# Feed-forward buffers in PSUM, late values beside the last pair's tiles, and mixer B's queries projected between its units

**Profile.** The page is one execution under the profiler, slowest core; times in us unless marked ns, Lnnn a source line. Parts: engine busy times, 40 slices in busy tenths (PEclk is TensorE's granted clock), DMA queues, the critical chain, the costliest instruction groups (busy, mean ns, idle before and its releaser), DMA issues.

```text
span 955.5 us, 17436 instructions; the slowest of 8 cores (950.2 to 955.5 us)
## 1 busy us (share of the span) xinstructions
PE 894.4 (94%) x6837; PEld 821.0 (86%) x6837; DVE 475.7 (50%) x1195; ACT 386.5 (40%) x899; POOL 284.9 (30%) x158
## 2 busy tenths in 40 slices
PE   2899999999999999998988999898999989999999
PEld 2799988888878998886777998888999967999998
DVE  1650345444552104454336899999621567344520
ACT  3731545455455115554334433434442357233310
POOL 1511432223233104220024576767894000000000
PEclk9999999999999999998557999999999989999999
DMA  6930763213134206210027345555673980588830
GB/s 180 252 86 19 188 125 93 76 49 99 53 102 128 70 1 184 70 57 15 1 77 213 96 148 157 152 159 151 171 225 126 321 290 2 177 261 292 290 118 15
DMA packets 41051, 126.33 MB, mean 132 GB/s; under 512 B 5463, under 2 KB 13297, under 8 KB 39466
## 3 DMA queue, kind: packets, MB, share of 16 engines
q1 hardware_dynamic: 39338, 113.56, 39.1%
q10 hardware_dynamic: 1536, 11.13, 4.5%
q0 software_dynamic: 96, 0.52, 0.3%
HBM read 121.16 MB, written 15.69 MB: 143 GB/s over the span
## 4 chain that ended last, share of the span: by engine, by line
PE 71%; DVE 15%; issue 7%; ACT 4%; DMA 2%; POOL 1%; SPq 0%; DVEq 0%; ACTq 0%; POOLq 0%
PE ps L604 11%; PE ps L606 10%; PE ps L605 10%; PE ps L1506 8%; PE ps L1065 8%; PE ps L1124 4%; PE ps L1530 4%; PE ps L1028 4%; DVE arena L1564 3%; DVE arena L1559 2%; DVE arena L1562 2%; DVE arena L1566 2%; DVE arena L637 2%; PE ps L1775 2%; PE ps L1838 2%
## 5 line engine op out<-in xcount | busy, mean ns | idle before, releaser
L604 PE MATMUL ps<-xh,w_hi 128*128 128x260 f32 (+3 forms) x720 | 213.5, 296 | 9.3 <-issue 7.5
L606 PE MATMUL ps<-xh,w_lo 128*128 128x260 f32 (+3 forms) x720 | 204.5, 284 | 0.0
L605 PE MATMUL ps<-xl,w_hi 128*128 128x260 f32 (+3 forms) x720 | 204.4, 284 | 0.0
L599 POOL TENSOR_TENSOR w_lo<-w_raw,w_hi 128x1024 fp32r<-128x1024 f32 x52 | 129.2, 2493 | 245.6 <-ACT w_hi L595 245.6
L604 PEld LDWEIGHTS ps<-xh,w_hi 128*128 128x128 f32 x720 | 136.8, 190 | 15.4 <-issue 12.5
L605 PEld LDWEIGHTS ps<-xl,w_hi 128*128 128x128 f32 x720 | 137.1, 190 | 0.8
L606 PEld LDWEIGHTS ps<-xh,w_lo 128*128 128x128 f32 x720 | 136.6, 190 | 0.0
L599 POOL TENSOR_TENSOR w_more<-arena,w_more 128x1024 fp32r<-128x1024 f32 x26 | 64.3, 2485 | 28.5 <-ACT w_more L595 28.5
L1310 POOL TENSOR_TENSOR arena<-arena,rope 128x260 f32<-128x260 f32 (+2 forms) x48 | 39.1, 815 | 100.4 <-ACT arena L1163 100.0
L604 PE MATMUL ps<-xh,w_more 128*128 128x260 f32 (+1 forms) x224 | 64.4, 287 | 4.8 <-issue 4.8
L1227 DVE TENSOR_TENSOR arena<-ps,rope 128x260 f32<-128x260 f32 (+2 forms) x48 | 19.9, 414 | 95.9 <-PE ps L1028 95.8
(11 more groups left out here) (216 smaller groups left out, 1994.0 us busy)
## 6 DMA issues: line engine op xcount, KB each, us to landing
w_raw<-in_weights SPq DMA_DIRECT2D x73, 512.0 KB, 4.6
late_f<-in_weights SPq DMA_DIRECT2D x64, 512.0 KB, 5.6
arena<-in_weights SPq DMA_DIRECT2D x51, 512.0 KB, 4.6
out_cache<-in_cache ACTq DMA_DIRECT2D x23, 356.0 KB, 4.3
arena<-in_x SPq DMA_DIRECT2D x4, 512.0 KB, 9.1
out_v_a<-arena SPq DMA_DIRECT2D x2, 1024.0 KB
out_cache<-in_cache ACTq DMA_DIRECT2D x7, 292.0 KB, 4.2
arena<-in_cache SPq DMA_DIRECT2D x24, 64.0 KB, 3.2
```

The source lines that it names most:

```text
L599: eng.tensor_tensor(ring_lo[a_slot(u)], raw(u), ring_hi[a_slot(u)].bitcast(F32), ALU.subtract).then_inc(w_lo_dve if lo_on_dve(u) else w_lo ...
L604: pe.matmul(out, w[0], x[0], start=first, stop=False)
L605: pe.matmul(out, w[0], x[1], start=False, stop=False)
L606: return pe.matmul(out, w[1], x[0], start=False, stop=last)
```

**Old kernel.**

| | us |
|---|---|
| time, median of 3 runs (lowest to highest) | 955.03 (954.66 to 955.62) |
| the profiled execution's own time | 957.29 |
| its span, slowest core (core 3) | 955.5 |
| spans of the 8 cores | 950.2 to 955.5 |
| TensorE matmul busy | 894.4 (94%) |
| VectorE busy | 475.7 (50%) |
| ScalarE busy | 386.5 (40%) |
| GpSimd busy | 284.9 (30%) |

**Task.**

```python
# layer 0, mixer A: three groups of (window, dilation), 8 heads of 64
for g, (window, dil) in enumerate(((128, 1), (512, 4), (2048, 16))):
    q = rope(rms_norm(qkv[:, :, 0, g], q_g[g]), pos)
    k = rope(rms_norm(qkv[:, :, 1, g], k_g[g]), pos)
    v = qkv[:, :, 2, g]
    ...
o = jnp.einsum('gnthd,gnth->nthd', outs, softmax(lses over g))   # merged by denominators
h = h + o.reshape(n, T, 512) @ w_out

# both layers: feed-forward with a causal depthwise conv of width 3
u = rms_norm(h, g) @ w_up                                        # 1024 -> 2 * 2816
uc = jnp.concatenate([conv_state, u], axis=1)
c = sum((conv_w[j] * uc[:, j:j + T] for j in range(3)), conv_b)
gate, val = jnp.split(c, 2, axis=-1)
h = h + (jax.nn.silu(gate) * val) @ w_down                       # 2816 -> 1024

# layer 1, mixer B: 16 query heads, 2 shared K/V heads, window 128, sinks
q = rope(rms_norm(hn @ b_w_q, q_norm_g), pos)
o = attention(q, k_sh, v_sh, window=128)
o = o * sigmoid(lse - sinks)
h = h + o.reshape(n, T, 1024) @ b_w_out
```

**Modification.** Three parts. First, the second block of values is projected after pair 3's queries and keys, its 17 tiles between the last pair's attention tiles; pair 2's and pair 3's products of values and shares and all four output copies move behind or between them, the last pair gets its own buffers for shares and cached values and its own output bank, and the weight ring has 8 slots instead of 6 in mixer A. Second, in layer 0's feed-forward the SiLU result and the gated product live in one PSUM bank each instead of two SBUF buffers each; norm 3's squares, scaled values and reciprocal live in PSUM; the saved conv state enters the last column by one `tensor_scalar` that reads PSUM and not by a separate add; its taps are summed ahead, during the output projection. Third, in mixer B only the first three query projections stand ahead of the attention units; the other six pieces are projected between units into one bank, and the units' outputs use one bank instead of two.

```diff
-PARTS = (("v", 0), ("kq", 0), ("kq", 1), ("kq", 2), ("v", 1), ("kq", 3))
+PARTS = (("v", 0), ("kq", 0), ("kq", 1), ("kq", 2), ("kq", 3), ("v", 1))
...
+    def values_with_pair(blk, p):
+        for n, t in enumerate(LATE_VALUES):
+            order.append(("ev", "v", blk, t))
...
+            if n < 8:
+                order.append(("sx",) + tile(p, n))
+            if n >= 8 and (n - 8) % 3 < 2:
+                order.append(("pv", p - 1 + (n - 8) % 3, TILES[(n - 8) // 3]))
+            order.extend(turn(p, n - 2))
+            order.extend(scale(p, n - 1))
+            order.extend(score(p, n))
+            if n + 2 < NVAL:
+                product_step(("v", blk), n + 2)
+            order.extend(score_cached(p, n))
...
+        order.append(("vst", blk))
+        order.extend(("pv", x, TILES[3]) for x in (p - 1, p))
+        order.extend(("os", x) for x in range(PAIRS))
...
-    pair_with_next(1, ("v", 1))
+    pair_with_next(1, ("kq", 3))
     pieces_end(2)
-    values(1, ("kq", 3))
-    pair_with_next(2, ("end", 0))
+    pair_with_next(2, ("v", 1))
     pieces_end(3)
-    pair_alone(3)
-    order.append(("os", PAIRS - 1))
+    enable(v_unit(1, 1) + 1)
+    values_with_pair(1, 3)
```

```diff
-        n_sq0, n_sq1, n_sum, n_rinv, n_xf_buf, tails, st_sum, late = carve(
+        st_temp, n_sum, n_xf_buf, tails, st_sum, late = carve(
...
+            squares = (0, 1) if no == 4 else (E_BANK, RAW_BANK)
             return Norm(no, n, lambda k: h[:, k, off:NQ],
-                        ((n_sq0[:, 0:n], n_sq1[:, 0:n]), n_sum[:, 0:n], n_rinv[:, 0:n], lambda k: xf[:, k, :]),
+                        ([ps[:, b, 0:n] for b in squares], n_sum[:, 0:n], ps[:, BX, 0:n],
+                         lambda k: ps[:, (E_BANK, RAW_BANK, 3)[k % 3], 0:n]),
...
+                if l == 0:
+                    self.e, self.raw = [ps[:, E_BANK, 0:self.m]] * 2, ps[:, RAW_BANK, 0:self.m]
...
-                v.tensor_scalar(to, u[:, 2:n], w[2], w[3], ALU.mult, ALU.add).then_inc(conv_step, 1)
+                v.tensor_scalar(to[:, 0:m - 1], u[:, 2:n - 1], w[2], w[3], ALU.mult, ALU.add).then_inc(conv_step, 1)
+                v.tensor_scalar(to[:, m - 1:m], u[:, n - 1:n], w[2], st_sum[:, l, ch:ch + 1], ALU.mult, ALU.add)
...
-            v.tensor_tensor(to[:, m - 1:m], to[:, m - 1:m], st_sum[:, l, ch:ch + 1], ALU.add)
+            if l:
+                v.tensor_tensor(to[:, m - 1:m], to[:, m - 1:m], st_sum[:, l, ch:ch + 1], ALU.add)
...
-            if c >= 2 and z.l == 0:
-                v.wait_ge(f_hi_ready, z.chunks + c - 1)
-            to = z.f[:, c, :] if z.l else z.raw[c % 2]
+            if c and z.l == 0:
+                v.wait_ge(f_hi_ready, z.chunks + c)
+                v.wait_ge(f_lo_ready, z.chunks + c)
+            to = z.f[:, c, :] if z.l else z.raw
             v.tensor_tensor(to, z.val[c % 2], z.e[c % 2], ALU.mult).then_inc(f_raw, 1)
```

```diff
         def mixer_b_order():
...
-            for t in range(1, KC + 1):
-                order.append(("ev", t))
-                order += [("main", t + 1)] * (t < KC) + [("s1", t)]
...
-            for s in range(2, UNITS_B):
-                order += tile(s)
-            for s in range(UNITS_B, UNITS_B + 3):
-                order += tile(s)
+            for s in range(UNITS_B + 3):
+                c, tau = divmod(s, NTAU)
+                t, more = c + 2 + (tau > 0), []
+                if t <= KC:
+                    order += [("aux", t)] if tau == 0 else [("main", t)] * (tau == 1)
+                    more = [(("rt", "ev", "s1")[tau], t)]
+                order += tile(s) + more
...
-                    if u >= 2:
-                        pe.wait_ge(b_oh, u - 1)
-                    else:
-                        pe.wait_ge(b_ln, KC + u)
+                    if u:
+                        pe.wait_ge(b_oh, u)
...
-                    o = ps[:, (BO, SSQ)[u % 2], 0:BROWS]
+                    o = ps[:, BO, 0:BROWS]
```

More of the change, by code:

```diff
@@ L201 @@
 V_SMALL = NVAL
+LATE_VALUES = [0, 1, 2, 3, 4] + [i + r for r in range(4) for i in (5, 9, 13)]
 BLOCK_PAIRS = 2
@@ L267, in used @@
         later = [x for x in range(u + 1, U_FFN0) if a_slot(x) == a_slot(u)]
-        if a_slot(u) < 3 and later:
+        if later:
             enable(later[0])
@@ L272, in product_step @@
         kind, x = phase
[L273 to L280, removed]
+        if kind == "v" and n < NVAL:
+            order.append(("v", x, (FIRST_VALUES, LATE_VALUES)[x][n]))
+            order.extend(("small", x, g) for g, at in enumerate(((6, 12, 14), (2, 5, 6))[x]) if n == at)
         elif kind == "kq" and n < NPIECE:
@@ L316, in first_values @@
         order.append(("sev", 0))
[L318 to L326, removed]
-            else:
-                product_step(following, t + 2 - NVAL)
-        order.append(("sev", blk))
+        order.append(("vst", 0))
     def piece_begins(p, i):
@@ L397, in pair_with_next @@
                 order.append(("ckl", p + 1))
-            if n in (8, 9) and following == ("v", 1):
-                enable(v_unit(1, 1) + n - 8)
+            if n == 8 and following == ("v", 1):
+                enable(v_unit(1, 1))
         order.append(("kc", p + 1))
[L401 to L415, removed]
+        if following != ("v", 1):
+            order.append(("cvl", p + 1))
     product_step(("v", 0), 0)
@@ L670, in norm_scale @@
                     v.wait_ge(n_live, 1)
+            if k >= 3 and z.no == 3:
+                v.wait_ge(n_lo, z.first_out + k - 2)
             v.tensor_tensor(z.xf(k), z.of(k), z.r, ALU.mult).then_inc(n_xf, 1)
@@ L890, in build, with out_bank, outs_before @@
         PRODUCTS = [s for s in ORDER if s[0] in ("main", "v")]
+        PVS = [s for s in ORDER if s[0] == "pv"]
+        def out_bank(p):
+            return SSQ if p == LAST else BO
+        def outs_before(bank, steps):
+            return max([n + 1 for n, s in enumerate(x for x in steps if x[0] == "pv") if out_bank(s[1]) == bank], default=0)
         def nth(steps, step):
@@ L1176, in mixer_a_act @@
                     act.wait_ge(proj_full, job + 1)
-                    if blk and t == 0:
+                    if blk and t == LATE_VALUES[0]:
                         act.wait_ge(pv_done, 4 * BLOCK_PAIRS * blk)
@@ L1209, in mixer_a_act @@
                         ins = act.copy(o_a[rows, p, :].rearrange("p (j r) -> p r j", r=4)[:, RES[step[2]], :],
-                                       ps[rows, BO, at:at + NR])
+                                       ps[rows, out_bank(p), at:at + NR])
                     ins.then_inc(o_out, 1)
@@ L1407, in __init__ @@
                 bufs = carve(late, *[NQ] * 8)
-                self.gate, self.val, self.e, self.raw = [[b[:, 0:self.m] for b in bufs[2 * i:2 * i + 2]] for i in range(4)]
+                self.gate, self.val, self.e = [[b[:, 0:self.m] for b in bufs[2 * i:2 * i + 2]] for i in range(3)]
+                if l == 0:
+                    self.e, self.raw = [ps[:, E_BANK, 0:self.m]] * 2, ps[:, RAW_BANK, 0:self.m]
                 self.chunks = FC * l
@@ L1462, in sum_behind, with state_taps_dve @@
                 norm_sum(v, z, n)
+        def state_taps_dve(v):
+            v.wait_ge(late_in, 16 * 3)
+            for l in range(2):
+                s0, s1_ = st_sum[:, l, :], st_temp[:, 2 * FC * l:2 * FC * (l + 1)]
+                v.tensor_tensor(s0, st[:, l, 0, :], cw[:, l, 0, :], ALU.mult).then_inc(st_step, 1)
+                v.tensor_tensor(s1_, st[:, l, 1, :], cw[:, l, 1, :], ALU.mult).then_inc(st_step, 1)
+                v.wait_ge(st_step, 3 * l + 2)
+                v.tensor_tensor(s0, s0, s1_, ALU.add).then_inc(st_step, 1)
+            v.wait_ge(st_step, 6)
+            v.tensor_tensor(st_sum[:, 0, :], st_sum[:, 0, :], cw[:, 0, 3, :], ALU.add).then_inc(st_step, 1)
         def aout_dve(v):
@@ L1528, in ffn_pe @@
                     pe.wait_ge(f_raw if z.l else f_lo_ready, z.chunks + c + 1)
+                elif n in (2, 3) and c == 0 and z.l == 0:
+                    pe.wait_ge(f_raw if n == 2 else f_lo_ready, FC)
+                out = ps[:, DOWN_BANKS[n % 4], 0:z.m]
                 if z.l:
-                    mm = pe.matmul(ps[:, 4 + n % 4, 0:z.m], late_w(u)[:, b, :], z.f[:, c, :], start=c == 0, stop=c == FC - 1)
+                    mm = pe.matmul(out, late_w(u)[:, b, :], z.f[:, c, :], start=c == 0, stop=c == FC - 1)
                 else:
-                    mm = product(pe, ps[:, 4 + n % 4, 0:z.m], [x[:, b, :] for x in w_parts(u, P)],
+                    mm = product(pe, out, [x[:, b, :] for x in w_parts(u, P)],
                                  [x[:, c, :] for x in z.f], c == 0, c == FC - 1)
@@ L1624, in silu_act @@
             act.wait_ge(conv_done, z.ups + 2 * c + 1)
-            if c >= 2:
-                act.wait_ge(f_raw, z.chunks + c - 1)
+            back = 2 if z.l else 1
+            if c >= back:
+                act.wait_ge(f_raw, z.chunks + c + 1 - back)
             act.activation(z.e[c % 2], z.gate[c % 2], ACT.Silu).then_inc(e_ready, 1)
```

(11 more changed lines are left out.)

174 lines of the change are left out of this document (113 added, 61 removed).

**Forecast.** The prediction counted what TensorE loses where it is not running at its rate, with VectorE setting the feed-forward's pace. Sum: 25 - 1.5 + 3 + 16 + 4 = 46 us, so 908 us, range 894 to 928.

**After the run.** New time over old: 0.9616, so faster.

The changed kernel takes 918.64 us (median of 4 runs: 917.25, 918.52, 918.76 and 1020.01 us) against 954.85 us for the kernel before. The ratio, without the longest run, is 0.9616, with a 95% interval from 0.9597 to 0.9635. The profiled execution took 918.52 us, its span is 916.7 us.

The account below looks back on a forecast made before the run.

Parts of the forecast that it names:

- mixer B: Mixer B, 770 to 810 us: TensorE loses 4 us idle and about 3 us of clock; filling with projections gives 4 us.
- the other three: Last pair's attention, 25 us less 1.5 us for late output copies; the norm after it, 3 us; layer 0's feed-forward, 16 us.
- the last pair's attention: Last pair, 440 to 510 us: about 25 us lost to clock, 6 us to waiting; late values bring 25 of 31 back.
- the norm: Norm after the last pair, 510 to 530 us: PSUM homes and moved state taps give 3 us, limited by three buffers.
- the feed-forward: Layer 0's feed-forward: VectorE falls from 6.5 to near 4 us per chunk, TensorE then sets the pace; 16 us gained.
- copying all outputs at the end: End of the last pair's attention: copying the outputs of all pairs there costs 1 to 2 us, 1.5 in the sum.
- GpSimd's share: Layer 0's feed-forward: GpSimd's part of the limit, taken off 15% of about 140 us to leave 16 us.
- The add's share: Layer 0's feed-forward: the 1.4 us in the 1.8 + 1.4 = 3.2 us that VectorE was to save per chunk.
- The feared chain through single PSUM buffers: Feed-forward chunks and mixer B units: single instead of double PSUM buffers chain ScalarE and VectorE; part of the near-960 us case.
- the price of a single output bank: Mixer B: one output bank instead of two takes back some of the 4 us from filling; no separate size given.
- The prediction's strongest way to a slower kernel: Single PSUM buffers chain ScalarE and VectorE, and the last pair still drops the clock: near 960 us; slower given 0.04.

**Why the prediction was right, and where it was not.**

The prediction was 908 us in a range of 894 to 928; the kernel takes 918.64 us, so the direction and the range held, and the gain of 36 us was forecast 10 us too high. That is one term: mixer B was forecast 4 us faster and is 5.4 us slower, while the other three together were forecast at 42.5 us and measured 43.4 us. That these three came so near is in part luck: the last pair's attention gave 2.9 us less than forecast, the norm 1.0 and the feed-forward 2.8 us more.

**The main cause of the gain** is two stages where TensorE did not run at its rate. Up to layer 0's output projection the kernel is 20.6 us faster (median of 8 cores), because the last pair's attention tiles no longer run alone near half clock: the mean granted clock there was 0.61 and is 1.00 with the late values' products between the tiles. Layer 0's feed-forward is 18.8 us faster, because VectorE, busy 99% of the time, no longer holds TensorE back.

**Attention of the last pair.** The prediction took 25 us back from the clock and the waits, less 1.5 us for copying all outputs at the end. Measured: 20.6 us. The mechanism holds. With the old order kept and 136 unread products put beside the last pair's tiles, the mean clock of the stretch rose to between 0.91 and 0.97 by core, and it became 2.2 us shorter although about 16 us of work was added; with 64 of them the clock held for half of it and the kernel took 948.80 us against 954.14 and 955.04. The size was a little high. The prediction read 25 us lost to the clock as the busy time times one minus the granted clock. By the same reckoning over the stretch, 25.5 us of it from 436 us on went to 0, the new order has 1.7 us elsewhere, and TensorE's idle time fell by 1.7 us; but the time fell by 20.6 us. So this product says more than a full clock gives back, also where only fillers were added, and the runs do not show where the other 5 us stay. TensorE still waits 4 us of 55 in this stretch after the change, 1.6 us of it ahead of the first output product, for the last copies.

**Norm after it.** 3 us were forecast, 4.0 us came. TensorE's wait ahead of the norm product is 1.6 us and was 4.7, and the clock stays at 1.00. These parts were not run alone, so how the 4 us split between the PSUM homes, the moved state taps and the clock is not shown.

**Layer 0's feed-forward.** 16 us were forecast from a VectorE time per chunk that would fall from 6.5 to near 4 us, after which TensorE sets the pace. It fell from 6.8 to 4.1 us, under TensorE's 5.8, and the stage gained 18.8 us. The mechanism was right, and the size came near by a deduction without a source: 15% of 140 us is 21, and the 5 us taken off it were called GpSimd's share. No such share shows, as TensorE is busy 124.40 of 124.40 us. What kept the gain of the convolutions, 23.4 us, from being the stage's is that the down products, the second product of the stage, used to run beside the last chunks; that is 4.6 us. The add's share was also put too high, since a one-element step of 270 ns took its place: two adds of 773 ns gave 1.0 us per chunk and not 1.4. What the forecast did not see is that half of the saving was enough. The prediction charged the buffers in PSUM and the removed one-element add together, as if each gave its share. With the two buffers back in SBUF the chunks took 125.6 us, with only the add back 126.2 us, with neither undone 124.7 us, and with both undone 148.6 us, where the kernel before took 148.1. Time is lost only while VectorE is over TensorE's pace, and each saving alone brings it under. The same runs rule out that the new chunk's order or its single buffers gave the gain: with both savings undone and that order kept it was all gone. The feared chain through single PSUM buffers did not bind either, as TensorE is never idle in that stage.

**Mixer B: the step that failed.** The prediction said that from 770 to 810 us TensorE loses 4 us idle and 3 us of clock, and that filling with projections gives 4 us. Measured: the stage went from 79.1 to 84.5 us, 5.4 us slower. Two things were wrong. First, there was hardly a hole to fill: the waits and the low clock of the old order sat in the 12 us where the units begin, and behind them TensorE was busy 34.61 of 36.30 us at a clock of 1.00, as the kernel before's busy time by stretch shows (TensorE is the first engine, the clock stands ahead of the last two numbers):

```profile
770.00:782.00 12.00, 9.13 (x37) 5.83 (x36) 7.33 (x35) 5.84 (x24) 0.00 (x0) 0.72 1.01 340
782.00:818.30 36.30, 34.61 (x236) 26.95 (x236) 23.17 (x115) 23.30 (x98) 0.00 (x0) 1.00 0.09 35
```

A unit step has few instructions but each is long. The third unit of each pair of heads gives the beat; its products of values and shares in the kernel before, and then after the change:

```profile
796.18 1.38 PE L1838 MATMUL ps<-arena 128*128 128x88 f32 x8
801.14 1.44 PE L1838 MATMUL ps<-arena 128*128 128x88 f32 x8 [0.40 <-ACT arena L1865]
```

```profile
744.70 1.41 PE L1931 MATMUL ps<-arena 128*128 128x88 f32 x8 [0.37 <-ACT late_f L2025]
752.25 1.42 PE L1931 MATMUL ps<-arena 128*128 128x88 f32 x8 [0.79 <-ACT late_f L2025]
```

Three units took 4.96 us; with one projection between them they take 7.55 us, and the projection is 2.0 us of products and its two small products 0.65 us. Next to nothing is hidden. Second, the price of a single output bank was named and put near nothing. It is 3.9 us of the 5.4: with a second bank for every third unit, the order kept, the stage took 80.6 us, and with mixer B wholly as before 80.2 us. The 1.1 us from there to 79.1 are not mixer B's order: TensorE idles as long as in the kernel before (5.4 and 5.5 us), and the clock's shortfall, the stage's length times one minus the granted clock, is 3.4 us and not 1.7, for a reason that stays open. In the changed kernel the two are 8.4 and 4.2 us, with the second bank 6.0 and 3.4 (all medians of 8 cores). Directly, TensorE waited 4.5 us in nine waits for the output copy on core 5. Some of these come at the end of the stage, together with a wait for a VectorE busy with the last query piece; TensorE was busy 2.20 of 4 us from 756 to 760 us, and then its clock fell to 0.50 and stayed there until the output projection:

```profile
756.00:760.00 4.00, 2.20 (x14) 1.36 (x12) 2.81 (x16) 1.97 (x10) 0.00 (x0) 1.00 0.01 4
760.00:764.00 4.00, 4.00 (x21) 3.21 (x21) 2.13 (x10) 2.34 (x9) 0.00 (x0) 0.66 0.00 0
764.00:778.00 14.00, 13.15 (x53) 11.05 (x53) 2.95 (x14) 3.97 (x18) 0.00 (x0) 0.50 0.00 0
```

At 0.50 the 14 us from 764 on hold half the work they could, so the low clock behind these waits cost about 7 us on this core. The old order had a dip as well, with a mean of 0.72 over 12 us where the units begin, so only the difference is a loss. That the waits brought the clock down is argued from this order of events and from the shorter dips with the second bank (a shortfall of 0 to 3.4 us by core against 3.4 to 8.5); with mixer B as before it still came to 1.7 to 6.8 us, so chance has a part in it. Cores whose dip was shorter took 83.5 us for the stage and those with the long one 86.9 us, and the slowest core sets the time. The prediction's strongest way to a slower kernel had named this chain of ScalarE and VectorE through single buffers; it is real in mixer B, at about 4 us, and absent in the feed-forward. Nor did the last pair drop the clock, which is 1.00 from 425 to 480 us.

**What to carry to other kernels.**

Before interleaving two stages, look for idle time at full clock in the stage that is to be filled: few instructions per microsecond are no hole, as 34.61 us busy of 36.30 showed. A stage where TensorE has light work is best given real products from elsewhere, which gave 20.6 us here; products that nobody reads raise the clock too, but where TensorE is the limit they eat most of what they give (5.9 us were left with 64 of them, 2.2 us with 136). And where two engines set the pace in turn, savings on one do not add: find the smallest set that brings it under the other, and keep scarce PSUM banks for what is on the path.

**What the runs showed of the hardware.**

- A VectorE operation of one element with both inputs in SBUF took 0.15 us beside an idle GpSimd, 1.4 us against its weight split, and once, in the changed kernel with the separate one-element add put back, 3.01 us. There GpSimd's timeline has two splits in a row, from 561.88 to 566.71 us; the add begins inside the first and ends with the second, at 566.72 us:

```profile
561.88 4.83 POOL L623 TENSOR_TENSOR w_lo<-arena,w_hi 128x1024 fp32r<-128x1024 f32 x2
```

```profile
563.71 3.01 DVE L1660 TENSOR_TENSOR arena<-arena 128x1 f32<-128x1 f32 x1
```

- An input in PSUM is enough to free the operation: in the changed kernel 169 of the 176 gate products of the 8 cores lie wholly inside a GpSimd split, and their median is 0.43 us.
- The time that such an operation is charged depends on the others: the gate product took 2289 ns in the kernel before, with the adds beside it, and 1549 ns in the changed kernel with its buffers back in SBUF and no adds. Its mean is a wait, so it can't be taken over to another order as a cost.
- In some of these runs the clock fell behind short gaps. In the kernel before with 64 unread products put beside the last pair's tiles, TensorE was busy 3.38 us of the 4 us up to 474 us, and then the clock fell to 0.50; with 136 it stayed at 1.00 up to 488 us on every core. In the changed kernel's mixer B it was 2.20 us of 4 that stood ahead of the fall, and once at 0.50 it stayed there for 14 us in which TensorE was busy 13.15 us. Gaps alone do not tell when it falls: from 470 to 480 us of the changed kernel TensorE was busy 7.04 us of 10, and the clock stayed at 1.00.
